# Diagonals for TensorE's rows: written by the vector engine from identity, Gelu and gate columns, in six buffers

### Which function is being tuned?

```python
def peer_ffn(h, w_q, sub_keys, u, v):
    ...                                  # top 16 of 128 x 128 keys, 4 heads
    gate = jax.nn.softmax(best, axis=-1)
    def block(args):                     # a block is 128 tokens
        hx, ex, gx = args
        ue = u[ex]
        act = jax.nn.gelu(jnp.einsum('btd,bthkd->bthk', hx, ue).astype(jnp.float32), approximate=False)
        ve = v[ex]
        return jnp.einsum('bthk,bthkd->btd', (gx * act).astype(ve.dtype), ve)
```

### Which lines change?

VectorE writes the diagonals: each is the identity times a Gelu column times a gate column, in one tensor_scalar operation with two per-partition column operands. It does so in `weights`, after the waits for Gelu and gate and before the gate product, which shrinks from four columns to the two that VectorE's own rows read. ScalarE's step for the diagonals goes, with its wait on `s_wgt`. There are six diagonal buffers in place of four. Which rows VectorE adds itself (`on_dve`) is as it was.

```diff
-RD = 4
+RD = 6
...
                 gt = gate[:, n % 4, :, :].rearrange("p h k -> p (h k)")
-                tt(wgt[:, k:k + 4], gel[:, k:k + 4], gt[:, k:k + 4], ALU.mult).then_inc(s_wgt, 1)
+                for s in range(4 * q, 4 * q + 4):
+                    if on_dve(s):
+                        continue
+                    r, c = pe_rank(s), s % SLOTS
+                    if r >= RD:
+                        dve.wait_ge(s_vused, r - RD + 1)
+                    ts(diag[:, r % RD, :], ident[:, :], gel[:, c:c + 1], gt[:, c:c + 1], ALU.mult,
+                       ALU.mult).then_inc(s_diag, 1)
+                tt(wgt[:, k + 2:k + 4], gel[:, k + 2:k + 4], gt[:, k + 2:k + 4], ALU.mult).then_inc(s_wgt, 1)
...
-                    if s % 4 == 1 and 1 < s <= TOTAL + 1:
-                        q = s // 4 - 1
-                        c0 = 4 * q % SLOTS
-                        act.wait_ge(s_wgt, q + 1)
-                        for j in range(3):
-                            if on_dve(4 * q + j):
-                                continue
-                            r = pe_rank(4 * q + j)
-                            if r >= RD:
-                                act.wait_ge(s_vused, r - RD + 1)
-                            act.activation(diag[:, r % RD, :], ident[:, :], ACT.Copy,
-                                           scale=wgt[:, c0 + j:c0 + j + 1]).then_inc(s_diag, 1)
```

### What does the profiler show before the change?

The page is one execution under the profiler, slowest core; times in us unless marked ns, Lnnn a source line. Parts: engine busy times, 40 slices in busy tenths (PEclk is TensorE's granted clock), DMA queues, the critical chain, the costliest instruction groups (busy, mean ns, idle before and its releaser), DMA issues.

```text
span 3686.0 us, 32208 instructions
## 1 busy us (share of the span) xinstructions
PE 2947.4 (80%) x10440; PEld 1874.4 (51%) x10440; DVE 2656.9 (72%) x5533; ACT 1018.8 (28%) x1985; POOL 1220.9 (33%) x1039
## 2 busy tenths in 40 slices
PE   8858879597886979779786988959798697975666
PEld 7645636374553646446453654636455364642222
DVE  2247776887778767887768877688777876788665
ACT  1112242233422333222321324223342233422111
POOL 0002343333333334333432244323343233434443
PEclk9778989798998989989898998979899898997888
DMA  3209999799998989989997999979999898998998
GB/s 140 114 34 378 356 395 381 309 390 366 374 359 327 397 314 357 351 334 370 400 405 299 384 375 394 362 301 395 361 371 351 319 399 317 357 353 332 421 413 344
DMA packets 178293, 1262.39 MB, mean 342 GB/s; under 512 B 20816, under 2 KB 21072, under 8 KB 27600
## 3 DMA queue, kind: packets, MB, share of 16 engines
q0 software_dynamic: 147456, 1073.81, 73.4%
q1 hardware_dynamic: 28368, 178.15, 11.9%
q10 hardware_dynamic: 2304, 8.39, 0.6%
HBM read 1251.88 MB, written 8.39 MB: 342 GB/s over the span
## 4 chain that ended last, share of the span: by engine, by line
PE 53%; DVE 22%; DMA 10%; issue 8%; ACT 6%; POOL 1%; ACTq 0%; DVEq 0%; POOLq 0%
PE acc L1184 21%; DMA ring<-in_peer,idx 10%; PE pD L960 8%; PE pA L1126 6%; DVE ring L681 6%; PE pA L1149 5%; PE pD L967 2%; PE pC L960 2%; DVE XB L656 2%; ACT L701 2%; DVE ar L544 1%; DVE ar L629 1%; PE pC L967 1%; PE pA L1029 1%; PE pC L993 1%
## 5 line engine op out<-in xcount | busy, mean ns | idle before, releaser
L380 POOL DMA_INDIRECT ring<-in_peer,idx x1024 | 1218.5, 1190 | 2438.8 <-PE acc L1184 1968.7
L1184 PE MATMUL acc<-ring,diag 128*128 128x512 f32 x2680 | 1400.4, 673 | 403.4 <-ACT diag L920 366.2
L681 DVE CUSTOM_DVE_ANT_0 ring<-ring,H 128x1024 f32<-128x1024 f32 x1024 | 1231.9, 1223 | 288.5 <-DMA ring<-in_peer,idx 279.3
L1184 PEld LDWEIGHTS acc<-ring,diag 128*128 128x128 f32 x2680 | 563.0, 217 | 1086.8 <-issue 608.1
L656 DVE SCALAR_TENSOR_TENSOR XB<-ring,wgt,XB 128x1024 f32<-128x1024 f32 x354 | 454.8, 1285 | 19.4
L909 ACT ACTIVATE gel<-dots 128x4 f32<-128x4 f32 x256 | 52.5, 205 | 1316.7 <-DVE dots L681 1315.5
L701 ACT ACT_TABLE_LOAD x291 | 373.4, 1283 | 19.2 <-DVE XB L669 9.1
L960 PE MATMUL pD<-hTx,wst 128*128 128x256 f32 x1344 | 340.7, 412 | 40.4 <-ACT kT L737 19.1
L960 PEld LDWEIGHTS pD<-hTx,wst 128*128 128x128 f32 x1344 | 276.1, 208 | 114.9 <-issue 38.5
L920 ACT ACTIVATE diag<-ident,wgt 128x128 f32<-128x128 f32 x670 | 222.8, 392 | 307.2 <-DVE wgt L646 306.9
L1149 PE MATMUL pA<-hTx,wst 128*128 128x256 f32 x896 | 200.3, 379 | 0.0
(11 more groups left out here) (186 smaller groups left out, 2747.7 us busy)
## 6 DMA issues: line engine op xcount, KB each, us to landing
wst<-in_w_all SPq DMA_DIRECT2D x133, 1024.0 KB, 9.4
ring<-in_w_all SPq DMA_DIRECT2D x19, 1024.0 KB, 14.9
ring<-in_peer,idx POOLq DMA_INDIRECT x1024, 9.8
ar<-in_x SPq DMA_DIRECT2D x8, 512.0 KB, 4.1
XB<-in_x SPq DMA_DIRECT2D x8, 512.0 KB, 7.9
stream<-XB ACTq DMA_DIRECT2D x8, 512.0 KB, 4.5
ar<-stream SPq DMA_DIRECT2D x8, 512.0 KB, 3.6
XB<-stream SPq DMA_DIRECT2D x8, 512.0 KB, 9.4
```

The costliest lines, as they stand in the source:

```text
L380: pool.indirect_dma_start(ring[:, s % RING, :], None, peer[:, :], bass.IndirectOffsetOnAxis(idx[:, n % 4, k:k + 1], 0)).then_inc(s_land[s ...
L681: dve.tensor_tensor_reduce(u, u, H[:, n % 3, :], 1.0, 0.0, ALU.mult, ALU.add, dots[:, k:k + 1]).then_inc(s_dot, 1)
L1184: mm = pe.matmul(acc[:, j * 512:(j + 1) * 512], diag[:, r % RD, :], ring[:, s % RING, D + j * 512:D + (j + 1) * 512], start=(k == 0), stop ...
```

### How long did it take before?

| | before |
|---|---|
| median of 3 executions | 3688.46 us (3683.02 to 3698.18) |
| profiled execution, its own time | 3687.75 us |
| its span | 3686.0 us |
| mean granted TensorE clock | 0.892 of full |
| TensorE matmuls busy | 2947.4 us (80%) |
| VectorE busy | 2656.9 us (72%) |
| ScalarE busy | 1018.8 us (28%) |
| HBM traffic | 1260 MB, mean 342 GB/s |

### What happened to the run time?

The kernel now needs 0.81% more time.

| | before | after |
|---|---|---|
| median of 5 executions each | 3688.46 us (3683.02 to 3698.18) | 3721.57 us (3708.43 to 3728.84) |
| profiled execution, its own time | 3687.75 us | 3708.43 us |
| its span | 3686.0 us | 3706.7 us |
| TensorE matmuls busy | 2947.4 us | 2953.2 us |
| VectorE busy | 2656.9 us | 2827.7 us |

The ratio of after to before is 1.0081, with a 95% interval of 1.0059 to 1.0103: some 30 us slower, against a forecast of 33 us faster. The profiled execution of after is the fastest of its five. The two traces therefore differ by only 21 us in span and show most of the loss, but not all of it.

The account below looks back on a forecast made before the run. The prediction took TensorE, VectorE and the DMA to share the bound in typical blocks, and the DMA alone to bound the last stretch. Its sum was 3688 - 65 + 32, about 3655 us, range 3595 to 3720.

Parts of the forecast that it names:

- The step that failed: VectorE's 670 added diagonal operations, 147 us: at its 22% of the chain that ended last, about +32 us lands.
- The other term: TensorE's waits for diagonals outside the DMA-bound end: about a quarter of 270 us given back, -65 us.
- The price of a diagonal: One 128-column tensor_scalar operation on VectorE: about 0.22 us each, 147 us for 670.
- The end of the kernel: Last stretch without the mixer, DMA share 1.01: no engine can shorten it; some 95 us of TensorE's idle gives nothing back.
- The wait on TensorE for a free buffer: VectorE's diagonal writes: six buffers keep it from waiting on TensorE in most quads.
- The rival: Top-16 stretches, paced by VectorE alone: half of 147 us lands, 3688 + 73 - 31 = 3730 us; slower had chance 0.20.
- the two terms: Whole kernel: +32 us for VectorE's added diagonals and -65 us for TensorE's waiting given back.

### Why was the prediction wrong?

The forecast was 3655 us, 33 us faster, in a range of 3595 to 3720; the change is 0.81% slower, 3721.57 us.

**Main cause.** VectorE, not TensorE, sets the pace in two stretches of 16 rows in each group of 128, rows 112 to 127 and the next group's 0 to 15 (called dense here), where it also does most of the choice of the next experts. With VectorE writing the diagonals only there and in the last group's rows 16 to 31 (178 of 670, 46 us of its time), the kernel took 3724.92 us, ratio 1.0114; with VectorE writing all but those, it took 3680.05 us, ratio 0.9982. In the traces of the change itself these stretches grew by 34.6 us at the seven places where one group ends and the next begins, and the other rows of those groups shrank by 10.3 us. The loss lies there.

The time of the dense stretches follows VectorE's work in them from kernel to kernel, and the time of the others does not (sums over seven groups, one trace each, in us more than before):

| diagonals written by VectorE | dense: its work, time | rows 16 to 111: its work, time |
|---|---|---|
| all but the dense ones | 3.5, 2.8 | 103.8, -7.3 |
| all, with one column operand | 31.7, 30.6 | 81.9, -0.4 |
| the dense ones alone | 36.3, 33.7 | 3.5, 7.8 |
| all (the change) | 40.3, 34.6 | 106.8, -10.3 |
| all as spares, beside ScalarE's | 48.3, 46.8 | 137.3, 46.8 |

**The step that failed: VectorE holds 22% of the chain that ended last, so about +32 us of the 147 us of added work lands.** A share of the chain over the whole span was used as the price of work that is spread over stretches with different limits. In the dense stretches 0.8 to nearly 1 of the added work lands (34.6 us of 40.3 in the change), so they alone cost more than the 32 us forecast for the whole kernel. Taking the chain's share by stretch would not have given this price either: before the change VectorE held 46% of the chain in the dense stretches and 14% in the others. Overall between a third and a half lands: saving 39 us of VectorE's work in the changed kernel (one column operand instead of two) brought 14 us, and 218 us more of it, spare diagonals beside ScalarE's, cost 97 us. Of the 171 us added here that is 60 to 75 us, an estimate from these two runs, where 32 was forecast.

**The other term: about a quarter of TensorE's 270 us of waiting for diagonals is given back, -65 us.** With 60 to 75 us lost and a net 30 us measured, what came back would be 30 to 45 us, an estimate. The term was too large for a reason that the traces show. The diagonals were ready much earlier: the first of a quad came 3.52 us after the end of its Gelu before and 2.08 us after it now, the mean over the 224 quads of the first 14 items. But TensorE started on it 1.98 us after it was written before, and 3.23 us after it now; so 1.44 us of earliness became 0.2 us of earlier start. TensorE issues in a fixed order and was still at earlier work when the first diagonal of a quad was written in 161 of the 224 quads (130 before). The waits of TensorE between 470 and 3400 us show the rest, first before, then after (total us, times, longest):

```profile
PE acc L1184 <- ACT diag L920: 280.1, 85, 10.0
PE pD L953 <- ACT ar L734: 55.0, 12, 7.7
...
PE acc L1184 <- DVE XB L663: 32.8, 12, 7.5
PE pB L1095 <- DVE ar L548: 28.7, 15, 3.3
PE pB L1135 <- ACT hTx L865: 18.6, 7, 4.2
```

```profile
PE acc L1180 <- DVE diag L652: 230.1, 54, 10.2
PE pD L949 <- ACT ar L742: 60.5, 12, 7.3
PE pB L1091 <- DVE ar L548: 47.1, 27, 3.3
...
PE acc L1180 <- DVE XB L671: 41.0, 12, 8.5
PE pB L1131 <- ACT hTx L873: 35.2, 7, 5.7
```

The wait for diagonals fell by 50 us, from 85 times to 54; the four others shown rose by 49 us, and two of those are on results of VectorE (L548, the attention's differences, and L663/L671, the last addition of a block's feed-forward part), which now come later.

**What held.** The price of a diagonal: 0.22 us was estimated, and 0.255 us of busy time each was measured (171 us in all, where 147 was forecast). The 351 ns of the profile is the mean length of one, of which about 90 ns overlaps the next. The end of the kernel, limited by the DMA, did not move (279.7 us before, 279.1 after, from row 16 of the last group to the last dot product). The wait on TensorE for a free buffer never showed in VectorE's waits. Six buffers with nothing else changed gave a ratio of 1.0003.

**The rival.** The strongest way to the other side was named: VectorE's work bunched in the top-16 stretches, half of it landing, 3730 us. It was right in kind and 8 us off; its terms, 73 us lost and 31 given back, lie within the estimates above. It should have been the main case. The sign was there before: in a dense stretch VectorE was busy 104 of 120 us and TensorE 82.

**Contention with GpSimd was not it.** Its gather lists, one for each row, grew from 1190 to 1248 ns each. The Trainium skill, "GPSIMD Engine Reference", Specifications, says that GpSimd shares its SBUF interfaces with VectorE and contends with some of VectorE's instructions; these lengths agree in direction. With 1239 ns, in the kernel where VectorE writes the diagonals outside the dense stretches only, the time was below that of before (ratio 0.9982). In the dense stretches themselves the lists took 1143 ns each before and 1152 after, 2 us for 222 of them, so this did not set the time.

**Nor were a later hand-over or the clock.** In the dense stretches the first diagonal of a quad is written 3.46 us after its Gelu, 3.95 before. The mean granted clock fell from 0.892 to 0.888, but the kernel with ratio 0.9982 had 0.889, and with VectorE writing the diagonals of the dense stretches alone one such stretch took 123.2 us instead of 119.8 at the same 0.83.

What stays open: the two terms overlap in rows 16 to 111, and their split (60 to 75 lost, 30 to 45 back) rests on two runs that differ from the change in more than VectorE's load, one of them uncertain by some 10 us. That early diagonals pay there for VectorE's added work is argued, not shown. Only the sums by stretch are measured.

### What carries over to other kernels?

Before moving work onto an engine, cut the span into the stretches of its schedule and look in each for the engine with the least idle time: work added there can cost nearly its full length (0.86 of it here, 34.6 of 40.3 us), and one such stretch can outweigh gains everywhere else. A result that is ready earlier helps only if its reader was waiting; measure the gap between the write and the read first. Here the move paid, by 0.2% (0.9982, 0.9969 to 0.9994), once ScalarE kept the diagonals of the stretches in which VectorE was full.

### What did the runs show of the hardware?

The small VectorE operations here are dominated by a fixed part. With one column operand, 128 columns took 283 ns and 256 columns 345 ns (medians), so 128 more columns cost 62 ns, which leaves some 220 of the 283 ns as the fixed part (an estimate). A second column operand with its second multiplication cost 60 ns, as much as doubling the columns (343 ns for 128). The Trainium skill, "VectorE: DVE Perf Modes", the section on the TRN2 errata, says that each VectorE or ScalarE instruction that reads SBUF pays a fixed extra latency whatever its size; these lengths agree, but they overstate the price of a run of independent operations: back to back, the starts lay 201 and 258 ns apart, and with a semaphore wait between them 381 ns.
